# The last 344 tokens of a layer norm: two-step shift, squares of shifted values, two tiles on GpSimd

## The diff under test

For block 2 alone (`END`), the mean is taken in two steps. TensorE multiplies the sum of the first six row tiles by the ones between the fourth and fifth k of group (6, 2); VectorE subtracts 8/6 of it, which is the mean of those six tiles, from all eight tiles (`shift`): from 6 and 7 before their groups are added, from 0 to 5 before the last group is added. ScalarE squares the shifted tiles. The mean of what is left comes from tiles 6 and 7 alone (`rest`, PSUM bank 0); its square, times 8, is taken from the sum of squares, and it is subtracted from the tiles in a second step. GpSimd adds four of the squares, and it subtracts and multiplies for tiles 0 and 1 of block 2, and multiplies for tiles 6 and 7 of block 1, whose affine steps move behind block 2's Exp. The variance of block 1 is multiplied two k later in its group, and its scaling on VectorE comes one group later. Three semaphore pairs of an early stage share one counter each; that part is not shown.

```diff
@@ -63,6 +63,13 @@
 SB = CH // 4
 LAST_BANKS = [3 * m + b for m, b in LAST[:HELD]]
 SQ_SLOTS = 6
+END = NB - 1
+SHIFT_OF = 6
+END_SQUARES = (6, 0, 1, 2, 3, 4, 5, 7)
+END_POOL = (0, 1)
+END_ACT = (2, 0, 3, 1, 4)
+END_DVE = (5, 6, 7)
+POOL_SCALED = (6, 7)
 LOW_AFTER = 2
 OUTS = [(m, b) for b in range(NB) for m in range(2, KD)]
 AHEAD = [*range(HEADS, KD), *range(HEADS - 1)]
...
@@ -658,6 +667,9 @@
             if n >= KD * (NB - 1) + SQ_SLOTS:
                 return hb[1][:, blk(n % KD - SQ_SLOTS)]
             return ub[n % SQ_SLOTS // NB][:, blk(n % NB)]
+
+        end_mean = hb[0][:, blk(0)]
+        end_square = hb[1][:, blk(END)]
 
         def half(buf, slot):
 
...
@@ -1442,14 +1454,17 @@
                 act.wait_ge(cache_out[s], 16 * JT)
             act.wait_ge(a_lo, JT)
             def squares(b):
-                for m in range(KD):
-                    act.wait_ge(xc2, KD * b + m + 1)
-                    n = KD * b + m - SQ_SLOTS
+                for i, m in enumerate(range(KD) if b < END else END_SQUARES):
+                    if b == END and m >= SHIFT_OF:
+                        act.wait_ge(*evacuated_last(m, b))
+                    else:
+                        act.wait_ge(xc2, KD * b + m + 1)
+                    n = KD * b + i - SQ_SLOTS
                     if 0 <= n < KD * (NB - 1) and n % KD < 5:
                         act.wait_ge(sq_used, 4 * (n // KD) + max(n % KD, 1))
                     elif 0 <= n < KD * (NB - 1):
                         act.wait_ge(sq_high, 2 * (NB + n // KD) + max(n % KD - 5, 1))
-                    me(act.activation(square(KD * b + m), R[:, m, blk(b)], ACT.Square), sq2)
+                    me(act.activation(square(KD * b + i), R[:, m, blk(b)], ACT.Square), sq2)
 
             def inverse(b):
                 act.wait_ge(var2, b + 1)
@@ -1457,22 +1472,35 @@
                 me.sync()
                 me(act.activation(hb[0][:, blk(b)], hb[0][:, blk(b)], ACT.Exp, scale=-0.5), rstd2)
 
-            def affine(b):
-                for m in range(KD if b < NB - 1 else KD - 2):
-                    act.wait_ge(t2, KD * b + m + 1)
-                    me(act.activation(R[:, m, blk(b)], R[:, m, blk(b)], ACT.Identity,
-                                      scale=ln_sb[:, 2, m:m + 1], bias=ln_sb[:, 3, m:m + 1]), y_ready)
+            def affine(b, m):
+                me(act.activation(R[:, m, blk(b)], R[:, m, blk(b)], ACT.Identity,
+                                  scale=ln_sb[:, 2, m:m + 1], bias=ln_sb[:, 3, m:m + 1]), y_ready)
 
             squares(0)
             inverse(0)
-            affine(0)
+            for m in range(KD):
+                act.wait_ge(t2, m + 1)
+                affine(0, m)
             squares(1)
             inverse(1)
-            affine(1)
-            act.wait_ge(mean2, NB - 1)
-            squares(2)
-            inverse(2)
-            affine(2)
+            for m in range(KD - len(POOL_SCALED)):
+                act.wait_ge(t2, KD + m + 1)
+                affine(1, m)
+            act.wait_ge(mean2, END)
+            squares(END)
+            act.wait_ge(mean2, NB + 1)
+            me(act.activation(end_square, psum[:, 0, 0:CW], ACT.Square), rest_act)
+            me(act.activation(end_mean, psum[:, 0, 0:CW], ACT.Copy), rest_act)
+            inverse(END)
+            for i, m in enumerate(POOL_SCALED):
+                act.wait_ge(t2_pool, i + 1)
+                affine(1, m)
+            for m in END_ACT:
+                if m in END_POOL:
+                    act.wait_ge(t2_pool, len(POOL_SCALED) + END_POOL.index(m) + 1)
+                else:
+                    act.wait_ge(t2, 2 * KD - len(POOL_SCALED) + m - len(END_POOL) + 1)
+                affine(END, m)
 
 
         @block.gpsimd
@@ -1578,7 +1606,7 @@
 
             for b in range(NB):
                 acc = hb[1][:, blk(b)]
-                top = KD - 2 if b else KD - 1
+                top = (KD - 1, KD - 2, SHIFT_OF - 1)[b]
                 for m in range(1, top + 1):
                     pool.wait_ge(*evacuated_last(m, b))
                     if m > 1:
@@ -1590,6 +1618,28 @@
                             add_squares(b - 1, k)
                         pool.wait_ge(sq_high, 2 * (NB + b))
                         pool.tensor_tensor(sqacc[:, 0, :], sqacc[:, 0, :], sqacc[:, 1, :], ALU.add).then_inc(sq2_all, 1)
+
+            pool.wait_ge(rstd2, END)
+            for m in POOL_SCALED:
+                pool.wait_ge(xc2, KD + m + 1)
+                pool.tensor_tensor(R[:, m, blk(1)], R[:, m, blk(1)], hb[0][:, blk(1)], ALU.mult).then_inc(t2_pool, 1)
+            pool.wait_ge(var2, END)
+            a = sqacc[:, 0, :]
+            for i in range(1, 4):
+                pool.wait_ge(sq2, KD * END + i + 1)
+                if i > 1:
+                    me.sync(summed)
+                summed = me(pool.tensor_tensor(a, square(KD * END) if i == 1 else a, square(KD * END + i), ALU.add),
+                            sq2_all if i == 3 else None)
+            pool.wait_ge(rest_act, 2)
+            off = {}
+            for m in END_POOL:
+                pool.wait_ge(xc2, KD * END + m + 1)
+                off[m] = me(pool.tensor_tensor(R[:, m, blk(END)], R[:, m, blk(END)], end_mean, ALU.subtract))
+            pool.wait_ge(rstd2, NB)
+            for m in END_POOL:
+                me.sync(off[m])
+                pool.tensor_tensor(R[:, m, blk(END)], R[:, m, blk(END)], hb[0][:, blk(END)], ALU.mult).then_inc(t2_pool, 1)
 
 
         @block.tensor
...
@@ -2017,7 +2067,7 @@
                 pe.wait_ge(racc2, b + 1)
                 if b:
                     pe.wait_ge(xc2, KD * b)
-                if b == 0:
+                if b == 0 or b == END:
                     nc.tensor.matmul(psum[:, 6, 0:CW], ones_ln[:, :], hb[1][:, blk(b)], start=True, stop=True).then_inc(mean2, 1)
                     return
                 nc.tensor.matmul(psum[:, 6, 0:CW], ones_ln[:, :], hb[1][:, blk(b)], start=True, stop=False)
@@ -2049,22 +2099,30 @@
                 if b == 0:
                     pe.wait_ge(*low_done(("last", q, m)))
                 pe.wait_ge(last_evac, i - HELD + 1)
-                if (m, b) in ((2, 2), (5, 2)):
-                    group(i, range(2))
-                    (mean if m == 2 else variance)(1)
-                    group(i, range(2, nk))
+                if (m, b) in ((2, 2), (5, 2), (6, 2)):
+                    cut = 2 if m == 2 else NK
+                    group(i, range(cut))
+                    if m == 2:
+                        mean(1)
+                    elif m == 5:
+                        variance(1)
+                    else:
+                        mean(END)
+                    group(i, range(cut, nk))
                 else:
                     group(i, range(nk))
                 if (m, b) == (3, 1):
                     mean(0)
                 elif (m, b) == (6, 1):
                     variance(0)
-            mean(NB - 1)
-            pe.wait_ge(rstd2, NB - 1)
-            for m in range(KD - 3):
-                pe.wait_ge(sq2, KD * (NB - 1) + m + 1)
-                nc.tensor.matmul(psum[:, 7, 0:CW], ones_ln[:, :], square(KD * (NB - 1) + m), start=(m == 0), stop=False)
-            pe.wait_ge(sq_high, 4 * NB)
+            for m in range(SHIFT_OF, KD):
+                pe.wait_ge(*evacuated_last(m, END))
+                last = nc.tensor.matmul(psum[:, 0, 0:CW], ones_ln[:, :], R[:, m, blk(END)], start=(m == SHIFT_OF), stop=(m == KD - 1))
+            last.then_inc(mean2, 1)
+            pe.wait_ge(rstd2, END)
+            pe.wait_ge(sq2_all, 3)
+            nc.tensor.matmul(psum[:, 7, 0:CW], ones_ln[:, :], sqacc[:, 0, :], start=True, stop=False)
+            pe.wait_ge(sq_high, 4 * NB + 2)
             nc.tensor.matmul(psum[:, 7, 0:CW], ones_ln[:, :], sqacc[:, 1, :], start=False, stop=True).then_inc(var2, 1)
 
 
...
@@ -2732,7 +2790,24 @@
                     dve.wait_ge(xc2, KD * b + m + 1)
                     me(TT(R[:, m, blk(b)], R[:, m, blk(b)], hb[0][:, blk(b)], ALU.mult), t2)
 
+            def shift(m, event=None):
+                r = R[:, m, blk(END)]
+                return me(STT(r, psum[:, 6, 0:CW], -KD / SHIFT_OF, r, ALU.mult, ALU.add), event)
+
+            shifted = {}
+
             for i, (m, b) in enumerate(LAST):
+                if (m, b) == (SHIFT_OF, END):
+                    dve.wait_ge(mean2, NB)
+                    for n in range(SHIFT_OF, KD):
+                        dve.wait_ge(row_in[n], 64)
+                        shifted[n] = shift(n)
+                if (m, b) == (KD - 1, END):
+                    for n in range(SHIFT_OF):
+                        dve.wait_ge(*evacuated_last(n, END))
+                        shift(n, xc2)
+                if b == END and m >= SHIFT_OF:
+                    me.sync(shifted[m])
                 dve.wait_ge(last_done, i + 1)
                 dve.wait_ge(row_in[m], 64)
                 me(TT(R[:, m, blk(b)], R[:, m, blk(b)], psum[:, LAST_BANKS[i % HELD], 0:CW], ALU.add), last_evac)
```

(73 more changed lines are left out.)

## The program it belongs to

```python
def layer_norm(x, g, b):
    xf = x.astype(jnp.float32)
    mu = jnp.mean(xf, axis=-1, keepdims=True)
    xc = xf - mu
    var = jnp.mean(xc * xc, axis=-1, keepdims=True)
    return (xc * lax.rsqrt(var + LN_EPS) * g.astype(jnp.float32) + b.astype(jnp.float32)).astype(x.dtype)
...
    ff, nb = conv_ffn(x, w_up[l], conv_w[l], conv_b[l], w_down[l], buf[l])
    x = layer_norm(ALPHA * x + ff, ln2_g[l], ln2_b[l])
```

## Baseline

| | us |
|---|---|
| time, median of 3 runs (lowest to highest) | 1206.28 (1204.57 to 1206.97) |
| span of the profiled execution, first to last instruction | 1202.6 |
| TensorE matmul busy in it | 1170.7 (97%) |
| VectorE busy | 815.5 (68%) |
| ScalarE busy | 507.9 (42%) |
| GpSimd busy | 174.7 (15%) |
| last group's addition on VectorE, start and duration | 1186.63, 0.51 |

### Its profile

How to read it: one execution, slowest core, us unless ns; L and a number is a source line. 1 busy time by engine, 2 the same in 40 slices (tenths; PEclk the granted TensorE clock), 3 DMA queues, 4 the chain that set the end, 5 groups by cost and what they waited for, 6 DMA issues and landing times.

```text
span 1202.6 us, 24076 instructions
## 1 busy us (share of the span) xinstructions
PE 1170.7 (97%) x9718; PEld 1128.5 (94%) x9718; DVE 815.5 (68%) x1493; ACT 507.9 (42%) x850; POOL 174.7 (15%) x145
## 2 busy tenths in 40 slices
PE   9999999999899999999999999999999999999996
PEld 8988889998788999999999999999999999999995
DVE  6995767557887557798637863686458743886556
ACT  5411212336755446665314541455135422554335
POOL 5210000100000244200210021001200120001453
PEclk9999999999999999999999999999999999999999
DMA  8431323518344411411372127222731265122512
GB/s 300 118 118 50 89 79 120 178 59 223 118 117 171 177 36 47 132 37 46 98 261 84 49 64 279 100 56 55 248 123 55 61 202 181 37 73 54 195 41 101
DMA packets 84815, 139.31 MB, mean 116 GB/s; under 512 B 26360, under 2 KB 52504, under 8 KB 84696
## 3 DMA queue, kind: packets, MB, share of 16 engines
q1 hardware_dynamic: 84704, 137.77, 35.9%
HBM read 97.89 MB, written 40.03 MB: 115 GB/s over the span
## 4 chain that ended last, share of the span: by engine, by line
PE 82%; DVE 11%; ACT 3%; issue 2%; DMA 1%; POOL 0%; SPq 0%; POOLq 0%; DVEq 0%; ACTq 0%
PE psum L1928 32%; PE psum L1900 15%; PE psum L1612 13%; PE psum L1631 6%; PE psum L2011 4%; PE psum L1689 4%; PE psum L1601 1%; DMA st<-in_xT 1%; DVE R L2527 1%; PE psum L1742 1%; DVE R L2733 1%; PE psum L1724 1%; DVE wl L2575 1%; DVE XL L2162 1%; PE psum L1737 1%
## 5 line engine op out<-in xcount | busy, mean ns | idle before, releaser
L1928 PE MATMUL psum<-XH,wh 128*128 128x258 f32 x640 | 181.3, 283 | 1.7 <-ACT ub L1310 1.4
L1928 PE MATMUL psum<-XH,wl 128*128 128x258 f32 x640 | 181.0, 283 | 0.0
L1928 PE MATMUL psum<-TR,wh 128*128 128x258 f32 x640 | 180.9, 283 | 0.0
L1928 PE MATMUL psum<-XL,wh 128*128 128x258 f32 x640 | 179.9, 282 | 0.0
L1560 POOL TENSOR_TENSOR wl<-raw,wh 128x512 fp32r<-128x512 f32 (+2 forms) x36 | 57.7, 1608 | 567.9 <-ACT wh L1259 557.2
L1928 PEld LDWEIGHTS psum<-XH,wh 128*128 128x128 f32 x640 | 121.0, 189 | 2.3 <-issue 2.3
L1900 PE MATMUL psum<-AH,wl 128*128 128x344 f32 x384 | 123.1, 320 | 0.0
L1900 PE MATMUL psum<-AL,wh 128*128 128x344 f32 x384 | 123.1, 320 | 0.0
L1900 PE MATMUL psum<-AH,wh 128*128 128x344 f32 x384 | 122.9, 320 | 0.0
L1928 PEld LDWEIGHTS psum<-XL,wh 128*128 128x128 f32 x640 | 121.5, 190 | 0.1
L1928 PEld LDWEIGHTS psum<-XH,wl 128*128 128x128 f32 x640 | 120.9, 189 | 0.0
(11 more groups left out here) (399 smaller groups left out, 2801.7 us busy)
## 6 DMA issues: line engine op xcount, KB each, us to landing
raw<-in_w_up SPq DMA_DIRECT2D x44, 512.0 KB, 4.0
ub<-rscr SPq DMA_DIRECT2D x16, 516.0 KB, 4.9
rscr<-ub SPq DMA_DIRECT2D x16, 516.0 KB, 3.3
raw<-in_w_dn SPq DMA_DIRECT2D x32, 256.0 KB, 3.3
raw<-in_w_units SPq DMA_DIRECT2D x15, 512.0 KB, 4.9
fscr<-st SPq DMA_DIRECT2D x10, 516.0 KB, 2.9
R<-in_xT SPq DMA_DIRECT2D x8, 516.0 KB, 6.7
RS<-rscr SPq DMA_DIRECT2D x8, 516.0 KB, 4.5
```

Of the source, the lines that this page charges most:

```text
L1928: ins = nc.tensor.matmul(psum[:, bank, 0:QW], a[:, k * P:(k + 1) * P], x, start=(start and p_ == 0), stop=(stop and p_ == 2), skip_group_c ...
```

## On the chip

The edit hardly moved the run time (+0.16%).

The changed kernel takes 1207.24 us (median; 1206.01 to 1210.03) against 1205.71 us before (1204.29 to 1206.98): ratio 1.0016, 95% interval 1.001 to 1.0022. It is slower by 0.16%, where 1204.4 us was predicted: a gain of 1.9 us on the 1206.28 us that three runs of the kernel before had given.

What follows compares the result with a forecast made beforehand. TensorE sets the pace until its last matmul group, then a serial chain; VectorE's twelve operations and three affine steps from 1190.5 end at 1197.8, 1.8 us before 1199.54, giving 1204.4 us, 8 in 10 between 1202.9 and 1206.2.

Steps and rivals of the forecast that it cites:

- The price of an operation beside GpSimd: VectorE's elementwise operations while GpSimd is busy: 0.53 us each (4.25 us for eight) instead of 0.44.
- The sum: VectorE's end of block 2: from 1190.5, twelve operations at 0.5 us and three at 0.41 end at 1197.8, not 1199.54.
- The inverse deviation 2.8 us earlier: Block 2's chain after the last group: second variance at 1191.4, Exp at 1192.4, 2.8 us earlier than before the change.
- the 1188.2 that was expected: VectorE shifts six tiles before adding the last one; that last addition was to be done at about 1188.2.
- VectorE as the new bound: Block 2's end: VectorE does twelve operations instead of eight, with three affine steps instead of two, giving back part of the gain.
- What GpSimd takes over: Block 2's end: GpSimd takes two tiles, leaving VectorE six to subtract and multiply, twelve operations at 0.5 us.
- TensorE's part: Last matmul groups: the 0.69 us wait goes, the six-tile mean waits for GpSimd's fourth addition (1182.5); last matmul 0.3 us later.
- The other side: GpSimd holds VectorE at 0.7 us an operation, mean stalls TensorE 1.5 us longer: end 1201.6, 1208.4 us; slower: 0.07.
- the main forecast: Whole kernel: VectorE's end 1.8 us earlier, same last-store time, so 1204.4 us; faster by over 0.2% with 0.4.
- the class within 0.2%: Outcome class for the whole kernel's time, within 0.2% of the kernel before; given a chance of 0.53.

## Review

### Why the prediction was wrong

The main cause of the miss: the tile operations given to GpSimd hold VectorE's. With GpSimd's six tile operations left out and nothing of VectorE's changed, the kernel took 1203.52 us, 1.85 under the kernel before beside it; with them it took 1207.24, 1.53 over. VectorE takes an operation of 128 x 344 whose two inputs lie in SBUF every 0.44 us alone (eight in 3.51) and every 1.15 us while GpSimd works, one for each of GpSimd's. GpSimd's additions took 0.92 us alone; its tile operations, which all ran beside VectorE, took 1.18 to 1.29. So each tile operation on GpSimd takes 0.44 us of work from VectorE and costs it some 0.7 us. The Trainium skill has a rule on this in SBUF — State Buffer, section Who interferes with whom: a VectorE instruction with two SBUF inputs contends with a GpSimd instruction that reads SBUF, and one with at most one SBUF input, outside the 2-port modes, does not. The traces agree with both halves: 1.15 us for each multiplication beside GpSimd, and 0.44 for each shift with one input from PSUM beside GpSimd's sums.

Point by point; ends are counted from the start of the down projection's last 252 matmuls, which the changed kernel reached 1.50 us later in its trace than the kernel before:

- **The price of an operation beside GpSimd, the step that failed.** The prediction said that such an operation takes 0.53 us instead of 0.44, from a row of eight multiplications in 4.25 us in the kernel before. That row is a mean of two speeds: GpSimd's additions, from 1178.10 to 1181.49, covered only 1.31 of its 4.25 us; one multiplication in it was followed by the next after 1.17 us, the others after some 0.43. In the changed kernel GpSimd covered four of the six multiplications of block 1, at 1.0 to 1.2 us each, and the six took 5.40 us. Over four groups of VectorE (these six, the correction, six subtractions, six multiplications) the sum of 13.85 us fell to 9.75 when GpSimd's tile operations were left out: 4.1 us on an engine with hardly a gap, and its end came 3.86 us earlier.
- **Where that went into the forecast.** The sum let VectorE begin the second subtractions at 1190.5 and take 0.5 us for each of twelve operations, to end at 1197.8. Less the 1.50 us, it began at 1193.39, 2.9 late, and the twelve took 7.27 us for 6.0, so it ended at 1201.85. The multiplications of block 1, ahead of 1190.5, had no term of their own in the sum. With GpSimd's tile operations left out VectorE ended at 83.87 us, which in the kernel before would be 1197.99: nearly the 1197.8 of the forecast. That this fits so well is partly luck, since it began 0.9 us later than forecast and the twelve were 0.6 us quicker.
- **The inverse deviation 2.8 us earlier: wrong.** Exp, its last step, ended at 82.03 us, where it ended at 1195.27 - 1114.12 = 81.15 before: 0.88 later. VectorE came late to the shift, so the last addition ended 1.9 us behind the 1188.2 that was expected (1191.58, less the 1.50); the sums and the correction were held too, and the last variance matmul took 1.51 us for 0.85. With GpSimd's tile operations left out Exp ended at 80.08, 1.07 earlier than before, so the rest of the 2.8 was not theirs: one sum was still held by GpSimd's additions (1.04 us for 0.52), and the matmul still took 1.52.
- **VectorE as the new bound: half seen.** Twelve operations for eight and three affine steps for two were counted, and the sum ran over VectorE, but only from 1190.5 on. In fact VectorE had hardly a gap from inside the multiplications of block 1 to its last step (0.36 of 19.4 us). Getting Exp ready 0.6 us earlier, by keeping the clock up, changed VectorE's end by 0.05 us or less, with the tiles on either engine.
- **What GpSimd takes over: worth less than nothing for VectorE.** With the tiles back on VectorE its end came 1.45 us earlier, and the kernel took 1206.32 us; its runs overlap with those of the changed kernel, so that the time alone does not show this gain. In the kernel before, two of the eight last multiplications put on GpSimd made the other six take 4.08 us where all eight took 3.51.
- **TensorE's part: right.** The wait of 0.69 us went, one of 0.49 us for the mean of the six tiles came, and the last matmul ended 0.39 us later (0.3 was expected).
- **The other side: the right mechanism, on a path that did not come.** The prediction named GpSimd holding VectorE as the way to a slower kernel, at 0.7 us an operation and 1208.4 us, and gave 0.07 to a kernel slower by more than 0.2%. The last twelve took 0.61 us each, and VectorE's end at 1201.85 is near the 1201.6 of that case. But that case also had the mean stall TensorE by 1.5 us longer, and TensorE's part came as in the main forecast; the delay ahead of the twelve was VectorE's own. The two ends agree by luck: VectorE began the twelve 1.4 us later than in that case, and they took 1.1 us less. By size the measured 0.16% lies in the class within 0.2%, which had 0.53; by direction it is this case.

What stays open: with the tiles on VectorE the end is still 0.86 us behind the kernel before, and the ratio's interval (1.0 to 1.0019) touches no change. The trace shows a full VectorE there, still held by GpSimd's additions: the eight multiplications of block 1 took 4.79 us for 4.25, and one sum 1.04 for 0.52, an estimate of 1.1 us together. What these additions, the second subtractions, the shift ahead of the last addition and the correction each cost was not tried one by one.

### What to carry to other kernels

Before moving a share of elementwise work from VectorE to GpSimd, look where each VectorE operation has its inputs: with both in SBUF, each helper operation here took 0.44 us from VectorE and held it for 0.7; one that reads PSUM was not held. Take the price from a stretch that overlaps fully; the mean of a row that overlaps for a third of its length hides it. And when a rewrite shortens the wait between engines by adding passes on one of them, check first whether that engine then has any gap left: if not, a shorter wait gains nothing, as the 0.6 us earlier Exp gained nothing here.

### What the runs showed of the hardware

- Beside GpSimd's two-input operations, VectorE's went in step with them, one for one, at 1.15 us from start to start for 0.44 alone. In runs of multiplications the extra time is some 0.7 us for each GpSimd operation: two of GpSimd's beside six of VectorE's made 4.07 us of 2.65, and 4.08 in the kernel before with two tiles moved. GpSimd's additions hold VectorE as its tile operations do: with the tile operations left out, two additions still made 3.94 us of 2.65.
- TensorE's granted clock fell from the 2.4 GHz level (1.00) to a mean of 0.61 in a stretch of 6.6 us and to the 1.2 GHz level (0.50) in the next, after 0.85 us of matmuls in the 3.1 us before; with matmuls of no use, 2.77 us of 3.1, it stayed at 1.00. In the kernel before, with 1.42 of 3.00 us and then 3.98 of 5.70, it stayed at 1.00 through both. An end that spares TensorE work can thus pay for it: 0.66 us on the last matmul here, though VectorE's end moved by 0.05 us or less, since it was full.
